# Prompt attention of a hybrid decoder in sixteen steps of two heads by 128 queries, with the selection's threshold work behind it

### Which function is being tuned?

```python
# prompt, 272 positions: 68 keys are chosen for each query, then attention over them
sc = index_scores(qi, w, k_idx)                 # sum over 8 heads of w * relu(qi . k_idx)
sc = where(key_pos <= q_pos, sc, -inf)
_, sel = top_k(sc, 68)
s = q . k[sel] / 8 + rel_bias[bucket(q_pos - sel)]   # 16 heads of 64, 4 key/value heads
o = softmax(where(dist >= 0, s, -inf)) . v[sel]
# samples: the same over 2048 cached keys in 16 pages of 128 rows plus 4 new ones, top 256
y_prompt = x_p[:, N_META:]                      # the rows of the meta tokens are dropped
```

### What does the change do?

The 16 meta queries are no longer computed: `QT_TILES` starts at position 16 and has two tiles of 128 rows; `KT_TILES` still cuts the 272 keys into 128, 128 and 16. In the index stage 16 units remain. Keys of the last block come through ScalarE's queue, and SyncE and GpSimd keep three blocks. The bias is loaded once, as one skewed tile whose right part serves the first query tile, times 8; nine products with `flip` put its rows in order and ScalarE copies them back. The mask is kept in half precision as `hidden_p`. Twelve of the 16 pages of sample 3 are loaded at the end of the stage into a place of their own.

In prompt attention a step is one query tile and two heads. TensorE adds `hidden_p` and query times key; one VectorE instruction adds the bias, negates and divides by 8, and takes the minimum; ScalarE takes the exponential of the negative; VectorE inverts both sums at once; ScalarE scales two identity matrices by them (`diag`); TensorE multiplies the exponentials by these instead of transposing; ScalarE copies to `pT`; TensorE multiplies by the values, heads alternating. VectorE does two selection rounds in each step, and all 26 pieces of the threshold work after the last step.

```diff
-QT_TILES = ((0, 128), (128, 128), (256, 16))
+QT_TILES = ((META, P), (META + P, P))
+KT_TILES = ((0, P), (P, P), (2 * P, META))
+EARLY = 12
 # index stage, SyncE and GpSimd
-                for c in range(2):
-                    load_keys(sp, 0, c)
+                load_keys(sp, 0, 0)
                 sp.wait_ge(brow_done, 2)
                 sp.dma_start(bias_rows, brow[:]).then_inc(stored, 16)
-                for c in range(2, C):
-                    load_keys(sp, 0, c)
+                load_keys(sp, 0, 1)
                 sp.wait_ge(stored, 16)
-                for t, (t0, m) in enumerate(QT_TILES):
...
+                sp.wait_ge(ended, NH)
+                src = bass.AP(bias_rows.tensor, bias_rows.offset, [[1, P], [2 * TP, 16], [1, TP]])
+                sp.dma_start(bias[1], src).then_inc(bias_in, 16)
+                load_keys(sp, 0, 2)
+                load_early_pages(sp, 0, cx.paged_sync[3])
-                for c in range(C):
+                for c in range(C - 1):
                     load_keys(pool, 1, c)
+                load_early_pages(pool, 1, cx.paged[3])
 # TensorE, ahead of key block 2
+                def turn_bias():
+                    pe.wait_ge(bias_in, 16)
+                    for k, cols_ in enumerate(strips):
+                        if k >= 3:
+                            pe.wait_ge(straight, k - 2)
+                        pe.matmul(ps[k % 3][:, 0:cols_.stop - cols_.start], flip, slopes[:, cols_],
                                   start=True, stop=True).then_inc(flipped, 1)
 # ScalarE: keys of the last block, 4 ahead of the units, the others after units
+                load_last_keys(act, 0, 4)
                     act.activation(relu_p[0:m, u % RELUS, :], ps[u % 3][0:m, 0:TP], ACT.Relu).then_inc(relued, 1)
+                    if u < 3:
+                        load_last_keys(act, 4 + 2 * u, 6 + 2 * u)
+                    elif u < 6:
+                        load_last_keys(act, 7 + u, 8 + u)
+                    elif u == 13:
+                        load_last_keys(act, 13, 23)
+                    elif u == 15:
+                        load_last_keys(act, 23, B * JB)
+                    if c == 2:
+                        for k, cols_ in enumerate(strips):
+                            act.wait_ge(flipped, k + 1)
+                            act.activation(slopes[:, cols_], ps[k % 3][:, 0:cols_.stop - cols_.start],
+                                           ACT.Copy).then_inc(straight, 1)
 # VectorE
-                v.wait_ge(bias_in, 48)
-                for t, (t0, m) in enumerate(QT_TILES):
-                    v.wait_ge(flipped, t + 1)
-                    v.tensor_tensor(bias[t][0:m], bias[t][0:m], ...
 # prompt attention, VectorE
+                def weigh(s):
+                    t, (p, g) = s % 2, chunks[s // 2]
+                    w = sum(QT_TILES[t])
+                    for hf in range(2):
+                        head = (2 * p + hf) * GROUP + g
+                        v.wait_ge(scored, 2 * s + hf + 1)
+                        if s >= 2:
+                            v.wait_ge(turned, 2 * (s - 2) + hf + 1)
+                        v.tensor_tensor_reduce(prob[t][:, hf, :], sbank[t][hf][:, 0:w], bias[t][:, head, :],
+                                               -HD ** -0.5, -PAD, ALU.add, ALU.min,
+                                               accum_out=stat[t][:, hf:hf + 1]).then_inc(maxed, 1)
+                for s in range(STEPS_P):          # 16
+                    weigh(s)
+                    pick(2 * s)
+                    strike(2 * s)
+                    invert(s)                     # reciprocal of two sums, after both exponentials
+                    pick(2 * s + 1)
+                    strike(2 * s + 1)
+                    if s % 2 and s >= 3:
+                        mix((s - 3) // 2)         # 256 columns of a finished chunk to mixT
+                v.wait_ge(masked, 2)
+                stage(0)
+                stage(1)
+                mix(NCH - 1)
+                for m in range(26):
+                    merge(m)
 # ScalarE
+                for s in range(STEPS_P):
...
+                        act.activation(prob[t][:, hf, :], prob[t][:, hf, :], ACT.Exp, bias=stat[t][:, hf:hf + 1],
+                                       scale=-1.0, accum_out=stat[t][:, 2 + hf:3 + hf]).then_inc(exped, 1)
+                    act.wait_ge(inverted, s + 1)
+                    for hf in range(2):
+                        act.activation(diag[t][:, hf, :], ident[:], ACT.Copy, scale=stat[t][:, 4 + hf:5 + hf]) \
+                            .then_inc(weighed, 1)
...
+                        act.activation(pT[t][:, hf].rearrange("p k q -> p (k q)"), tbank[hf][:, 0:(t + 2) * P],
+                                       ACT.Copy).then_inc(moved, 1)
 # TensorE: score(0), then score(s + 1), turn(s), collect(s - 1) for each s
+                def score(s):
...
+                        pe.matmul(sbank[t][hf][:, 0:w], ident_half[:], hidden_p[:, t, 0:w], start=True, stop=False)
...
+                        pe.matmul(sbank[t][hf][:, 0:w], projT[r, C_Q + p * 4 + g, t0:w], projT[r, C_AK + p, 0:w],
+                                  start=False, stop=True).then_inc(scored, 1)
+                def turn(s):
...
+                            mm = pe.matmul(tbank[hf][0:kw, k0:k0 + P], prob[t][:, hf, k0:k0 + kw], diag[t][:, hf, :],
+                                           start=True, stop=True, skip_group_check=True)
+                def collect(s):
...
+                    for kt, (k0, kw) in enumerate(KT_TILES[:t + 1] + KT_TILES[2:]):
+                        for hf in range(2):
...
+                            mm = pe.matmul(obank[n % 2][r, t * P:t * P + P], vrows[0:kw, kt, p * P + hf * HD:p * P + hf * HD + HD],
+                                           pT[t][0:kw, hf, kt, :], start=kt == 0, stop=kt == t + 1,
+                                           skip_group_check=True)
```

More of the change, by code:

```diff
@@ L1084, in attention_index @@
         blocks = [(c * BLOCK, BLOCK) for c in range(C)] + [(PAST, S)]
-        units = [(t, h) for t in range(3) for h in range(IH)]
+        units = [(t, h) for t in range(2) for h in range(IH)]
+        slopes = bias[1].rearrange("p h k -> p (h k)")
+        strips = [slice(c, min(c + 512, 16 * TP)) for c in range(0, 16 * TP, 512)]
         with nc.Block() as block:
@@ L1091, in load_keys, with load_last_keys, load_early_pages @@
                         load_page(eng, table, a["kidxT"], b, j, keys[:, b, j * PAGE:j * PAGE + PAGE], keys_in[odd][c])
+            def load_last_keys(eng, first, last):
+                for k in range(first, last):
+                    b, j = k // JB, (C - 1) * JB + k % JB
+                    load_page(eng, table, a["kidxT"], b, j, keys[:, b, j * PAGE:j * PAGE + PAGE], keys_in[0][C - 1])
+            def load_early_pages(eng, odd, sem):
+                for j in range(odd, EARLY, 2):
+                    load_page(eng, table, a["kv_pages"], 3, j, apart[:, j], sem)
             @block.sync
@@ L1350, in attend @@
         s_pT = spent("pv")("s_pT", [P, PAGES + 1, P])
-        qb = [late(f"qb{k}", [P, 2, 2, 32]) for k in range(2)]
         bank = [st.enter_context(nc.psum_tensor(f"pp_b{k}", [P, 512], F32)) for k in range(1)]
@@ L1369, in attend @@
                                         "normed", "returned", "mixed"))
-        U = 6
-        units = [(t, hf) for t in range(3) for hf in range(2)]
         chunks = [(p, g) for p in range(2) for g in range(GROUP)]
@@ L1460, in merge @@
                         v.wait_ge(ranked, 2)
[L1461 removed]
+                    elif m == 14:
                         v.wait_ge(spread, 48)
@@ new lines, in _ @@
+                pe.wait_ge(zeroed, 1)
+                score(0)
+                for s in range(STEPS_P):
+                    if s + 1 < STEPS_P:
+                        score(s + 1)
+                    turn(s)
+                    if s:
+                        collect(s - 1)
+                collect(STEPS_P - 1)
+                pe.wait_ge(counted, 2)
+                pe.wait_ge(mixed, NCH)
+                pe.matmul(s_out[:, 0:1], tie[:, 0, :], tau[:, 1:2], start=True, stop=False)
+                pe.matmul(s_out[:, 0:1], tie[:, 1, :], tau[:, 2:3], start=False, stop=True).then_inc(totaled, 1)
```

279 lines of the change are left out of this document (107 added, 172 removed).

### Where does the old version spend its time?

The page is one execution under the profiler, slowest core; times in us unless marked ns, Lnnn a source line. Parts: engine busy times, 40 slices in busy tenths (PEclk is TensorE's granted clock), DMA queues, the critical chain, the costliest instruction groups (busy, mean ns, idle before and its releaser), DMA issues.

```text
span 3178.1 us, 46839 instructions
## 1 busy us (share of the span) xinstructions
PE 2845.0 (90%) x18718; PEld 2455.4 (77%) x18718; DVE 1929.6 (61%) x3346; ACT 1091.9 (34%) x1362; POOL 220.3 (7%) x296
## 2 busy tenths in 40 slices
PE   3999955999997488787999999999999999999997
PEld 2999924887884133387999999988889999877786
DVE  3344416666665675256799999767665554444555
ACT  2222211111111111234444443456555543333442
POOL 0000000000002200200000000111112100010000
PEclk7999957889887555798999999999999999999998
DMA  2444310000003510753444445699898877777553
GB/s 118 147 157 158 132 42 7 21 12 11 22 11 89 169 73 5 262 190 121 166 176 172 169 168 173 218 340 340 328 344 335 322 260 270 253 284 265 189 196 135
DMA packets 145047, 544.18 MB, mean 171 GB/s; under 512 B 25417, under 2 KB 43698, under 8 KB 113618
## 3 DMA queue, kind: packets, MB, share of 16 engines
q1 hardware_dynamic: 109394, 402.78, 35.2%
q0 software_dynamic: 26240, 105.14, 9.4%
q10 hardware_dynamic: 9216, 33.56, 2.6%
HBM read 524.53 MB, written 16.80 MB: 170 GB/s over the span
## 4 chain that ended last, share of the span: by engine, by line
PE 44%; DVE 10%; DMA 1%; issue 1%; ACT 1%; SPq 0%; DVEq 0%; ACTq 0%
PE px_bank L255 11%; PE px_bank L256 11%; PE px_bank L257 10%; DVE px_w_r L2474 3%; PE px_pair L255 3%; PE px_pair L257 3%; PE px_pair L256 3%; PE px_pair L2317 2%; PE px_pair L2354 1%; DVE px_arena_top L2523 1%; DMA px_w<-in_w_o 1%; DVE px_arena_bi L2528 0%; ACT px_wh L2098 0%; DVE px_arena_hit L2578 0%; DVE px_arena_chosen L2586 0%
## 5 line engine op out<-in xcount | busy, mean ns | idle before, releaser
L2474 DVE TENSOR_TENSOR px_w_r<-px_w,px_wh 128x2048 fp32r<-128x2048 f32 x287 | 657.5, 2291 | 514.5 <-ACT px_wh L2098 511.2
L2098 ACT ACTIVATE px_wh<-px_w 128x2048 fp32r<-128x2048 f32 x287 | 549.8, 1916 | 938.4 <-PE px_bank L257 760.2
L255 PE MATMUL px_bank<-pe_high_r,px_wh 128*128 128x256 f32 (+1 forms) x2560 | 733.9, 287 | 29.7 <-DVE pe_low_r L2400 17.1
L256 PE MATMUL px_bank<-pe_low_r,px_wh 128*128 128x256 f32 (+1 forms) x2560 | 732.3, 286 | 0.0
L257 PE MATMUL px_bank<-pe_high_r,px_w_r 128*128 128x256 f32 (+1 forms) x2560 | 728.1, 284 | 0.0
L255 PEld LDWEIGHTS px_bank<-pe_high_r,px_wh 128*128 128x128 f32 x2560 | 486.5, 190 | 46.5 <-issue 25.9
L256 PEld LDWEIGHTS px_bank<-pe_low_r,px_wh 128*128 128x128 f32 x2560 | 485.3, 190 | 0.0
L257 PEld LDWEIGHTS px_bank<-pe_high_r,px_w_r 128*128 128x128 f32 x2560 | 482.7, 189 | 0.0
L255 PE MATMUL in_acc<-mixT_r,in_wh 128*128 128x304 f32 x784 | 239.0, 305 | 40.5 <-DVE in_w_r L315 40.5
L256 PE MATMUL in_acc<-x_inT_r,in_wh 128*128 128x304 f32 x784 | 238.1, 304 | 0.0
L257 PE MATMUL in_acc<-mixT_r,in_w_r 128*128 128x304 f32 x784 | 236.9, 302 | 0.0
(11 more groups left out here) (476 smaller groups left out, 4288.9 us busy)
## 6 DMA issues: line engine op xcount, KB each, us to landing
px_w<-in_peer_u SPq DMA_DIRECT2D x128, 1024.0 KB, 4.9
px_w<-in_peer_v SPq DMA_DIRECT2D x128, 1024.0 KB, 6.0
in_w<-in_w_in SPq DMA_DIRECT2D x49, 1024.0 KB, 4.8
px_w<-in_peer_wq SPq DMA_DIRECT2D x16, 1024.0 KB, 4.8
px_lay_u_x<-x_rows ACTq DMA_DIRECT2D x32, 512.0 KB, 6.9
px_arena_u_x<-x_rows ACTq DMA_DIRECT2D x32, 512.0 KB
px_w<-in_w_o SPq DMA_DIRECT2D x15, 1024.0 KB, 4.8
pq_pages<-in_kv_pages SPq DMA_DIRECT2D x48, 256.0 KB, 6.6
```

The lines of the kernel that those rows point to most:

```text
L255: pe.matmul(out, w_high, high, start=start, stop=False, skip_group_check=True)
L256: pe.matmul(out, w_high, low, start=False, stop=False, skip_group_check=True)
L2098: act.activation(w_high[t % 2][:], w[t % SL][:], ACT.Copy).then_inc(raised, 1)
L2474: v.tensor_tensor(w_low[t % SL][:], w[t % SL][:], w_high[t % 2][:], ALU.subtract) \
```

### How fast was the old version?

| what | us |
|---|---|
| median of three runs (3180.32 to 3185.87) | 3185.48 |
| profiled execution | 3179.79 |
| its span | 3178.1 |
| PE busy in the span (90%) | 2845.0 |
| DVE busy (61%) | 1929.6 |
| ACT busy (34%) | 1091.9 |

### Faster or slower?

Change in run time: -3.2%.

The changed kernel takes 3079.24 us (median of 4 runs, 3077.56 to 3086.2) against 3185.27 for the kernel before (4 runs, 3180.32 to 3185.87): ratio 0.9675, 95% interval 0.9657 to 0.9692, or 106 us. The execution that was profiled happens to be the longest of the four: 3086.2 us (span 3084.5), 93.6 less than the profiled one of before. Later the unedited kernel was run four times more: 3076.68 (3075.87 to 3078.09).

What follows compares the result with a forecast made beforehand. A late bias behind SyncE's key loads bounds the index stage; nearly full VectorE and TensorE bound prompt attention. Savings of 21 and 67 us make 88, taking 3185.48 to 3097, stated as 3095; range 3068 to 3128.

Steps and rivals of the forecast that it cites:

- VectorE's floor: Prompt attention: VectorE's own work per step would be 4.25 us, 68 us over sixteen steps.
- Index stage: Dropped third query tile, three key queues and earlier bias would save 21 us, bounds 7 and 24.
- The strips: Index stage: TensorE turns the bias in nine 512-column strips, taken at 10 us, 1.15 each at 2.4 GHz.
- The blocks behind them: Index stage: the remaining sample-key blocks after the bias strips would take 9 us, against 11 today.
- ScalarE's issues: Index stage: 32 key loads on ScalarE's queue cost it 35 us, only 1 us exposed; 14 us without cover.
- rival that the queues give little: Index stage gains only 7 to 16 us, total 3108 at the worse end; chance 0.12 together with two-pass fused instruction.
- a slow fused instruction makes it slower: Prompt attention rival: fused add-and-minimum beyond 3.2 us would make the kernel slower, say 3200 us; chance 0.03.
- 1.2 GHz with pairs overlapping: Prompt attention: TensorE's mean step at the low clock is 5.6 us if the two heads' products overlap, 7.9 without.
- The mixture: Prompt attention: steps at both TensorE clock levels would average 4.8 us, 77 us in all, bounds 68 and 126.
- The rival with TensorE at 2.4 GHz throughout: Prompt attention: 4.3 us a step, 69 us, saving 96 us to reach 3086; chance 0.20.
- Threshold work: After the last prompt step: threshold work, no longer covered by gaps, would take 26 us, bounds 22 and 32.
- Samples: Sample attention: 89.1 us from first product to last copy, expected unchanged within 4 us.

Runs made afterwards that it cites:

- second execution: The changed kernel run again without any edit and profiled a second time; 3076.68 us, ratio 0.9665.
- keys-back kernel: Against the changed kernel, the last block's 32 key loads went back from ScalarE to SyncE and GpSimd, 16 each; 3094.04 us, ratio 0.9703.
- unpaired kernel: Against the changed kernel, scores and collecting products were issued all of one head, then all of the other, not in turns; 3111.35 us, ratio 0.9758.

### Why the prediction came out as it did

The direction and the main causes hold; the time came out 16 us below the forecast of 3095 and below the 3085 to 3104 that the forecast gave itself, though inside the whole range. Most terms were a little dear (the index stage by 4.8 us, prompt attention by 6.7 in the profiled pair), and one, VectorE's floor, was wrong in its working.

- **Index stage**, 21 us predicted, 25.8 measured. The queue was the cause: undoing its two halves cost 12.9 and 11.0 us. The strips take 7.57 us and not 10: at a clock of 1.00 a strip costs 0.84 us, where 1.15 was worked out. The blocks behind them take 7.8 (1054.15 to 1061.9) and not 9. ScalarE's issues were counted as 1 us exposed, since its copies would end as today; they did, but without its issues TensorE starts some 10 us sooner (1027.49 against 1039.12, of which 1.2 lie ahead of the stage). The rival that the queues give little falls.
- **VectorE's floor**, 4.25 us a step predicted. This step failed: the fused instruction was taken at 0.42 and a readout of 0.1, 1.05 us a step. It takes 0.36 and 0.23 from start to start, the readout of 0.08 hidden under the next: 0.59 a step. The steps at 1.00 take 3.83, readout, rounds and a wait of 0.25 included. That a slow fused instruction makes it slower is excluded; splitting it costs 9 to 12 us.
- **TensorE**, 5.6 us a step predicted for 1.2 GHz with pairs overlapping, 7.9 without. Measured 5.7 to 6.0 and 8.40, both a little dearer: unpaired, the collects take 2.5 and 3.3 us where 2.0 and 3.0 were taken, and the four turns of an even step 2.5 where 2.2 was.
- **The mixture**, 4.8 us a step, 77 us. The two levels were right and their shares were not known: 71.3 us (1067.78 to 1139.08) is 4.46 a step, in the second execution about 4.2. The rival with TensorE at 2.4 GHz throughout does not hold, and yet the outcome lies below its 3086, because that too went by the floor of 4.25 and by 21 us in the index stage.
- **Threshold work**, 26 us predicted, 25.7 measured, with TensorE idle.
- **Samples**, unchanged within 4 us predicted, 3.0 more measured; in the rows above they lie between 89.4 and 96.6 with the same code, mostly near 93, so some of it may be real, though the kernel before has one profile only. Its cause was not tried.
- **The sum.** The profiled difference is 93.6 and that of the medians 106: the profiled execution of before lies 5.5 us below its median, that of after 7.0 above.

What stays open is when the clock rises: two, four, six or ten long steps were seen with the same turns and no spare products, and no run here fixes the number. In the keys-back kernel, with ten, the clock rose near 1137, some 24 us behind the last page loads.

### What carries over to other kernels?

Where two engines are close in a loop, work out the step at both levels of TensorE's clock, and treat the share of each as unknown; cheaper TensorE work (transposes for scaled-identity products) made the level matter less. By time it is not told apart from holding the level up with spare products (3071.42 and 3073.43 us). Before filling an engine's waits, ask which engine's pace the waits stand for: VectorE's waits here were there almost only at the low clock, and the rounds added for them were followed by more time at it. An issue moved to another engine's queue is not free: ask what that engine has to do next, and who waits for it. A queue that issues small loads is a bound of its own, visible as equal spacing at a low DMA share.

### What did the runs show of the hardware that was not expected?

- A two-tensor addition with a minimum over its result costs VectorE no more than the addition alone (434 and 434 ns for 272 columns, 300 and 298 for 144), and its readout of 83 ns lies under the next instruction.
- The same program had four long steps in one execution and six in another; the granted clock rose under page loads at a DMA share of 1.04 in one and as they ended in the other.
- In the unpaired kernel TensorE is busy 46.00 of 46.00 us, from 1129 to 1175, with no loads beside it, and the granted clock is 0.50 all the while.
- Turning four f32 tiles of 128 columns took TensorE 1.11 us by transposes and 2.60 by products with a scaled identity, at the same granted clock of 0.50.
